# The prompt's compression blocks as 66 more columns of the sample's first unit, and that unit's turns ahead of the last projections

## What was changed

The prompt has no hidden layer of its own any more. Its blocks are brought into the same form as the sample's turned rows: eight groups, in each 2 x 32 chunk columns and two columns of the position embedding. They lie behind the 256 sample columns of buffer 0, whose groups are now 322 apart. Units 0 (keys) and 4 (values) run their matmuls over all 322 columns; the other units as before. The GELU of the prompt (`Hq`) and its second layer are done inside the same unit, the second layer into columns 384 and on of bank 7. `prompt_hidden`, `prompt_blocks` and `prompt_second` are gone.

The four turns of unit 0 move ahead: two behind position 28 and two behind position 29 of `EARLY`. The turns use the banks 4 to 6 instead of 2 to 4 for this, and `block_scores_prompt` the banks 2 and 3 instead of 5 and 6. `prompt_high(0)` moves to position 27, behind the GELUs and a wait for eleven gate slices, since the buffers now lie over those slices; the turns' copies on ACT stand at positions 28 and 29. SP waits for the first eleven slices before it sends the twelfth. The wait for `hid_done` ahead of the Toeplitz loads is 8 instead of 10, again units 0 to 3. Buffers are laid out anew.

```diff
-        w1_hi = [ar_r(16064, 16, HID), ar_r(24260, 16, HID)]
-        XP = ar(4096, 16, 64)
-        XP_lo, XP_hi = ar_r(4096, 16, 64), ring_r[:, RING + 2, :].rearrange("p (a b) -> p a b", b=64)
+        w1_hi_k = ar_r(16064, 16, HID)
+        w1_hi_v = [ring_r[:, RING + 2, :].rearrange("p (a b) -> p a b", b=HID), ar_r(25316, 12, HID)]
+        XP = ar(4096, 8, 66)
...
-        XB = 16 * P + 2
-        XT_at = (11904, 20160)
-        XT_hi, XT_lo = [ar_r(o, 1, 2 * XB)[:, 0, :] for o in XT_at]
+        PITCH, XT_N = (322, 2 * P), (8 * 322 + 2, 16 * P + 2)
+        XT_hi = [ar_r(20160, 1, XT_N[0])[:, 0, :], ar_r(11264, 1, XT_N[1])[:, 0, :]]
+        XT_lo = [ar_r(22738, 1, XT_N[0])[:, 0, :], ar_r(13314, 1, XT_N[1])[:, 0, :]]
...
+        def turned(x, n, q):
+
+            ckv, ph = q // 2, q % 2
+            return at(x[n % 2], PITCH[n % 2] * 4 * ph + P * ckv, [[PITCH[n % 2], 4], [1, P]])
+
+        def prompt_part(x):
+
+            return at(x[0], 2 * P, [[PITCH[0], 8], [1, 66]])
+
+        def turn_bank(turn):
+
+            return bank(4 + turn % 3)
...
             def spill_gate(q):
                 eng.wait_ge(*out_of(EARLY[14 + q]))
-                if q == 1:
-                    eng.wait_ge(S["gate_moved"], 16)
+                if q == 11:
+                    eng.wait_ge(S["gate_moved"], 176)
...
-            eng.wait_ge(S["hid_done"], 10)
+            eng.wait_ge(S["hid_done"], 8)
...
             def prompt_high(kv):
                 eng.wait_ge(S["xp_ready"], 3 * kv + 1)
-                eng.activation(XP_hi, XP, ACT.Copy).then_inc(S["xp_ready"], 1)
+                eng.activation(prompt_part(XT_hi), XP, ACT.Copy).then_inc(S["xp_ready"], 1)
...
+                if i == GELU_AT:
+                    eng.wait_ge(S["gate_moved"], 176)
+                    prompt_high(0)
                 if i == GELU_AT + 1:
+                    turns_out(0, (0, 1))
                     eng.wait_ge(S["z_ready"], 4)
                     eng.wait_ge(S["fin_out"], 64)
-                    eng.wait_ge(S["gate_moved"], 16)
                     for q in range(4):
                         cmp_weights_high(0, q)
                 if i == GELU_AT + 2:
-                    prompt_high(0)
+                    turns_out(0, (2, 3))
...
+                bias = pb[:, 2 * kv + h:2 * kv + h + 1]
+                if n % 4 == 0:
+                    link(eng.activation(bias, bank(hid % 2)[:, 320:321], ACT.Copy))
+                    eng.activation(Hq[:, h, :].rearrange("p (a b) -> p a b", b=CB_P), bank(hid % 2)[:, 2 * P:320].rearrange("p (a b) -> p a b", b=32)[:, :, 0:CB_P],
+                                   ACT.Gelu_apprx_tanh, bias=bias)
...
-            prompt_blocks(0)
-            turns_out(0, range(4))
-            prompt_second(0)
             for n in range(8):
-                if n == 4:
-                    prompt_blocks(1)
...
                 if kv:
-                    eng.wait_ge(S["hid_done"], 2)
+                    eng.wait_ge(S["xp_ready"], 3)
                 for par in range(2):
                     for k in range(KV):
...
-                        for half in range(2):
-                            eng.tensor_copy(XP[64 * par:64 * par + 64, 8 * half:8 * half + 8, CB_P * k:CB_P * (k + 1)],
-                                            src[:, :, half:half + CB_P])
-                eng.memset(XP[:, :, 63:64], 0.0)
+                        eng.tensor_copy(XP[64 * par:64 * par + 64, :, 32 * k:32 * k + 32], src)
...
             xp_fill(0)
             raw_copy(0)
+            eng.wait_ge(S["gate_moved"], 176)
+            for x in (XT_hi, XT_lo):
+                eng.memset(f32(x[0][:, XT_N[0] - 2:XT_N[0]]), 0.0)
+            prompt_low(0)
+            turns_low(0, (0, 1))
             for q in range(4):
                 cmp_weights_low(0, q)
-            prompt_low(0)
+            turns_low(0, (2, 3))
             raw_copy(1)
...
+                    if turn == 0:
+                        eng.wait_ge(S["kvt_taken"], 10)
                     if turn >= 3:
                         eng.wait_ge(S["turn_split"], turn - 2)
...
+                if h == 0 and n % 4 == 0:
+                    eng.wait_ge(S["w1_split"], 4 * (kv + 1))
+                    eng.wait_ge(S["xp_ready"], 3 * (kv + 1))
+                cols = PITCH[0] if n % 4 == 0 else 2 * P
                 for q in range(16):
-                    o = XB * (n % 2) + 2 * P * (q % 8) + q // 8
-                    x = slice(o, o + 2 * P)
-                    ins = three_terms(bank(hid % 2)[:, 0:2 * P], w1_hi[kv][:, q, r], w1_lo[kv][:, q, r], XT_hi[:, x], XT_lo[:, x], q == 0, q == 15)
+                    o = PITCH[n % 2] * (q % 8) + q // 8
+                    x = slice(o, o + cols)
+                    ins = three_terms(bank(hid % 2)[:, 0:cols], w1_high(kv, q)[:, r], w1_lo[kv][:, q, r], XT_hi[n % 2][:, x], XT_lo[n % 2][:, x], q == 0, q == 15)
...
             for i, name in enumerate(EARLY):
                 gemm(name, normed(0) if i == 0 else None)
...
+                if i in (GELU_AT + 1, GELU_AT + 2):
+                    turns(0, (0, 1) if i == GELU_AT + 1 else (2, 3))
...
-            prompt_hidden(0)
-            turns(0, range(4))
-            eng.wait_ge(S["kvt_taken"], 15)
-            second(0)
             for n in range(8):
-                if n == 4:
-                    prompt_hidden(1)
                 if n < 7:
                     turns(n + 1, (0, 1))
                 if n:
-                    second((n - 1) // 4)
-                if n == 4:
-                    second(1)
+                    second(n - 1)
                 hidden(n, 0)
```

## The program it belongs to

```python
def compress(rows, pe, w1, w2):
    ch = rows[:, :n_chunks * CMP_STRIDE].reshape(b, n_chunks, CMP_STRIDE, N_KV_HEADS, HEAD_DIM)
    blocks = jnp.concatenate([ch[:, i:i + n_cmp] for i in range(r)], axis=2)
    blocks = blocks + pe[:, None, :]
    flat = jnp.transpose(blocks, (0, 1, 3, 2, 4)).reshape(b, n_cmp, N_KV_HEADS, CMP_BLOCK * HEAD_DIM)
    return jax.nn.gelu(flat @ w1) @ w2
```

## Baseline

| | us |
|---|---|
| median of 3 runs | 1164.57 (1161.36 to 1165.46) |
| the profiled execution | 1161.94 |
| its span | 1159.8 |
| mean granted clock of TensorE | 0.973 of full |

### Its profile

The page is one execution under the profiler, slowest core; times in us unless marked ns, Lnnn a source line. Parts: engine busy times, 40 slices in busy tenths (PEclk is TensorE's granted clock), DMA queues, the critical chain, the costliest instruction groups (busy, mean ns, idle before and its releaser), DMA issues.

```text
span 1159.8 us, 20478 instructions
## 1 busy us (share of the span) xinstructions
PE 1107.1 (95%) x8817; PEld 1051.8 (91%) x8817; DVE 478.4 (41%) x992; ACT 415.9 (36%) x699; POOL 344.4 (30%) x169
## 2 busy tenths in 40 slices
PE   4999999999999998987899999999999999999996
PEld 3899999999999986754799999999999999999996
DVE  3995886012431145673267242232322321101453
ACT  3456322352222247768432332223222222222313
POOL 2542323320100001012143543433434344445320
PEclk9999999996997999998999999999999999999999
DMA  9543274853529003425362232233322322223302
GB/s 214 127 106 94 74 223 114 235 177 116 182 54 113 1 1 146 174 88 167 113 185 79 86 92 83 83 91 92 91 78 87 91 83 87 85 85 99 128 19 77
DMA packets 164853, 125.27 MB, mean 108 GB/s; under 512 B 21211, under 2 KB 153787, under 8 KB 162716
## 3 DMA queue, kind: packets, MB, share of 16 engines
q1 hardware_dynamic: 160840, 106.92, 33.5%
q0 software_dynamic: 3456, 16.78, 4.1%
q10 hardware_dynamic: 468, 0.27, 0.1%
HBM read 110.18 MB, written 15.69 MB: 109 GB/s over the span
## 4 chain that ended last, share of the span: by engine, by line
PE 84%; DVE 4%; ACT 4%; issue 3%; POOL 2%; DMA 2%; SPq 1%; ACTq 1%; DVEq 0%; POOLq 0%
PE pair L1772 19%; PE pair L1774 19%; PE pair L1773 19%; PE pair L1941 4%; PE pair L1942 4%; PE pair L1943 4%; PE pair L1779 3%; PE pair L2099 2%; ACT arena L1078 2%; POOL ring_r L697 1%; PE pair L1936 1%; PE pair L2076 1%; PE pair L2086 1%; DMA ring<-in_w_in 1%; DVE arena L1209 1%
## 5 line engine op out<-in xcount | busy, mean ns | idle before, releaser
L697 POOL TENSOR_TENSOR ring_r<-ring,ring_r 128x1024 fp32r<-128x1024 f32 (+2 forms) x123 | 292.0, 2383 | 495.8 <-ACT ring_r L805 495.8
L1773 PE MATMUL pair<-uT_r,ring_r 128*128 128x272 f32 (+1 forms) x1328 | 382.9, 288 | 0.0
L1772 PE MATMUL pair<-arena_r,ring_r 128*128 128x272 f32 (+1 forms) x1008 | 296.1, 294 | 2.8 <-DVE zT_r L1209 2.1
L1774 PE MATMUL pair<-arena_r,ring_r 128*128 128x272 f32 (+1 forms) x1008 | 293.3, 291 | 0.0
L1772 PE MATMUL pair<-zT_r,ring_r 128*128 128x272 f32 x928 | 270.6, 292 | 0.0
L1774 PE MATMUL pair<-zT_r,ring_r 128*128 128x272 f32 x928 | 268.5, 289 | 0.0
L1773 PEld LDWEIGHTS pair<-uT_r,ring_r 128*128 128x128 f32 (+1 forms) x1328 | 249.7, 188 | 0.7
L1772 PEld LDWEIGHTS pair<-arena_r,ring_r 128*128 128x128 f32 (+1 forms) x1008 | 190.2, 189 | 5.3 <-issue 3.6
L1774 PEld LDWEIGHTS pair<-arena_r,ring_r 128*128 128x128 f32 (+1 forms) x1008 | 190.1, 189 | 0.4
L1772 PEld LDWEIGHTS pair<-zT_r,ring_r 128*128 128x128 f32 x928 | 174.7, 188 | 0.5
L1774 PEld LDWEIGHTS pair<-zT_r,ring_r 128*128 128x128 f32 x928 | 174.6, 188 | 0.0
(11 more groups left out here) (331 smaller groups left out, 1467.1 us busy)
## 6 DMA issues: line engine op xcount, KB each, us to landing
ring<-in_w_in SPq DMA_DIRECT2D x26, 512.0 KB, 4.4
ring<-in_w_ffn_gate SPq DMA_DIRECT2D x22, 512.0 KB, 3.9
ring<-in_w_ffn_up SPq DMA_DIRECT2D x22, 512.0 KB, 3.8
ring<-in_w_ffn_down SPq DMA_DIRECT2D x16, 512.0 KB, 4.0
gate_spill<-arena SPq DMA_DIRECT2D x16, 272.0 KB, 5.8
arena<-gate_spill SPq DMA_DIRECT2D x4, 1088.0 KB, 9.7
ring<-in_w_o SPq DMA_DIRECT2D x8, 512.0 KB, 3.9
ring<-in_w_ple_gate SPq DMA_DIRECT2D x8, 512.0 KB, 4.0
```

Of the source, the lines that this page charges most:

```text
L697: eng.tensor_tensor(ring_r[:, n % RING, 0:slab_size(n)], ring[:, n % RING, 0:slab_size(n)], hi, ALU.subtract).then_inc(S["slab_split"], 1)
L1772: eng.matmul(out, w_hi, x_hi(k)[:, cols], start=n == 0, stop=False)
L1773: eng.matmul(out, w_hi, x_lo(k)[:, cols], start=False, stop=False)
L1774: ins = eng.matmul(out, w_lo, x_hi(k)[:, cols], start=False, stop=n == len(steps) - 1)
```

## Measured

The kernel now needs 2.5% less time.

The changed kernel takes 1133.92 us (median of 4 runs, 1132.73 to 1135.41) against 1163.44 (4 runs, 1161.36 to 1165.46) of the kernel before: a ratio of 0.9747 with an interval of 0.9724 to 0.9770, 29.5 us less. The profiled execution took 1135.41 with a span of 1133.3, so it is the slowest of the four; the profiled execution of before was near the fast end of its runs. Between these two the gain is 26.5.

The account below looks back on a forecast made before the run. TensorE, busy 95% of the span, bounds the kernel. Gains 19.9 + 18.2 less 5.3, 0.8 and 0.6 make 31.4 us: 1130.5 on the profiled execution, 1133.2 from the median, 1132 between; range 1126 to 1141.

Parts of the forecast that it names:

- Head of the stage: From the last projection to unit 0 on TensorE: unit 0 starts at 269.0 instead of 288.88, gaining 19.9 us.
- Second prompt part: Between units 3 and 4 only a pair of turns and a second layer remain, 1.47 us: gain 18.2.
- The ridden columns: In units 0 and 4, 322-column matmuls step at 0.150 us, costing 5.3 in all, bounds 1.0 and 21.3.
- ACT and the spills: Ahead of the ng projection: turn copies have 1.3 us margin, no spill wait; rival of late ACT, 1133, chance 0.09.
- The hole and the clock: Ahead of unit 0: rival that TensorE's gap halves the clock, losing 1.7 us, or 3.4 with a second stretch; chance 0.30.

Follow-up runs that it names:

- the grouped one: Changed kernel with the prompt's 66 columns as their own matmuls again, 48 in one go ahead of each half's wide ones in units 0 and 4: 1160.43 us.
- the one with late copies: Changed kernel with ACT's first two turn copies of unit 0 behind the four K weight copies instead of ahead: 1134.16 us.
- three alternating: Changed kernel with the prompt's 66 columns as their own matmuls, alternating with the wide ones: 1156.74 us; traced executions at 1149.63, 1148.78 and 1165.75.
- the other widths: Changed kernel with the unit halves run at 322 down to 96 columns, leaving out part of the hidden layer: 1139.66 us in one run.
- the alternating ones with unit 0 first: Changed kernel with the 66 columns as own matmuls alternating with wide ones, and unit 0's first half right behind the gate turns: 1144.76 us.
- riding in that same order: Changed kernel with unit 0's first half right behind the gate turns, ahead of unit 1's turns: 1129.39 us.

## Afterwards

### Why the prediction was right

The time (1132 said, 1133.92 measured), the direction and the bounding engine came out as said, and so did the sum's large terms. Point by point:

- **Head of the stage.** Everything ahead of it came 1.45 later in this trace: the first projection began 0.98 later and a wait for ACT was 0.46 longer (it is 0.9 to 1.3 in the traces with the same code ahead of it, so I put both down to the execution). With that, 269.0 + 1.45 = 270.45 was due for unit 0; it was 270.64. The wait for the raw copy that I had put at about 1.4 was 1.66, put down to it as said. One premise was wrong without harm: I had the data of gather(1) there by 266.0, and POOL issued it at 260.96 with a landing 7.0 later, at 267.96. The gate turns end at 268.16, so both release the raw copy (268.27) at nearly the same time, and the trace names the gate turns.
- **Second prompt part.** Unit 4 starts 1.55 (331.61 - 330.06) behind the turns, 1.47 said.
- **The ridden columns.** 0.150 a step said, 0.148 to 0.150 measured; cost 5.3 as in the sum.
- **ACT and the spills.** No wait of TensorE for ACT ahead of ng. The margin, 1.3 said, was about 1.9: 3.9 of weight copies in front made a wait of 2.02.
- **The hole and the clock.** Here the likeliest case was the wrong one. I gave 0.50 to a clock that stays and 0.30 to one that falls behind the hole; it fell in both traces of the changed kernel. The price was right: unit 0's first half took 8.73 (to the turns at 279.37) instead of 48 steps of 0.150, 1.5 lost, 1.7 said. Of the eight traces with this hole the clock fell in five (both of the changed kernel, the grouped one, the one with late copies, one of three alternating) and stayed in three (two alternating, the other widths), so in this case it is a matter of the single execution. The Trainium skill, "TensorE: Matmul & The Clock Gate", section "HAM oscillation — how this bites in real kernels", has a TensorE begin its next burst at the lower rate after waits for transfers. The waits in its example are longer than the 1.66 here, so the page doesn't settle this case.
- **The block scores** aren't in the sum. In this trace the clock fell behind them and not in that of before: unit 7 and the second layer ahead of it took 1.5 more. The alternating kernel, traced three times, lost the clock there in two of the three, so it goes by the execution and is no part of the change's price.

The profiled gain is then 31.4 - 1.45 - 1.5 - 1.5 = 26.95, and the last unit ended 26.8 earlier. The medians, 29.5 apart, probably hold less of these three, which differ from one execution to the next; that isn't shown. Both traced executions of the changed kernel were the slowest of their sets, so how often the others lost the clock isn't known, and that the median came so near 1132 is partly luck.

Where the gain comes from is told by differences of the experiments. Against the kernel before in the same set of runs, the grouped narrow matmuls gain 0.9, the alternating ones with unit 0 first 18.1, riding in that same order 31.8. The first difference, 17.3, is narrow matmuls at the full clock, the hole closed and unit 1's turns in their other place; the second, 13.6, is the floor, for which the rows give 15.6 (192 pairs at 2 x 0.1156 against a step of 0.150; the medians of before differ by up to 1.7 from one set of runs to the next). In the order of the changed kernel itself the three alternating runs at 1147 to 1150 gain about 12.5 and riding 29.5, so there the floor makes some 17. The clock and the hole, and the floor, make about half each. The prediction saw both in the earlier trace rows, but didn't divide them. The turns' move, the other half of the change's name, brings nothing by itself that these runs can tell (a ratio of 0.9733 with and without it).

### What to carry to other kernels

A split matmul of 66, 160 or 232 columns with 128x128 weights cost the same 0.112 here, so a few columns belong on a matmul that runs anyway with the same weights; riding cost a quarter of what matmuls of their own do. Behind a gap in TensorE's work, put first what needs nothing late, and wide matmuls rather than narrow ones: those had the clock back at 274.5, after 3.3, while the narrow and the alternating ones ran on at half of it. Moving work ahead of a wait paid nothing here, since the same work could fill the wait.

### What was not expected of the hardware

A busy TensorE can stay at the half clock: 41.5 us of alternating 66- and 256-column matmuls without a gap ran at 0.50, while 322-column ones behind the same hole were at 1.00 from 274.5 on. In the traces here a stretch of alternating ones kept the level that it had after its first half microsecond. Narrow matmuls in a row lost the clock with no gap ahead: in the kernel before at 348.66, 5.1 us into them, and in the grouped kernel's unit 4 right behind 48. The floor of a step nearly doubles with the half clock (0.112 and 0.213), so it goes with TensorE's clock. What made the clock fall behind the hole or the block scores in one execution and stay in another is open.
